# Differential-attention scores multiplied from 64 partitions each, in the two halves of TensorE's rows

**Profile.** How to read it: one execution, slowest core, us unless ns; L and a number is a source line. 1 busy time by engine, 2 the same in 40 slices (tenths; PEclk the granted TensorE clock), 3 DMA queues, 4 the chain that set the end, 5 groups by cost and what they waited for, 6 DMA issues and landing times.

```text
span 2529.4 us, 45585 instructions; the slowest of 8 cores (2523.5 to 2529.4 us)
## 1 busy us (share of the span) xinstructions
PE 2412.5 (95%) x18109; PEld 1593.0 (63%) x18160; DVE 1235.8 (49%) x2162; ACT 900.7 (36%) x1285; POOL 134.7 (5%) x223
## 2 busy tenths in 40 slices
PE   3889999899999999999999999999999999999995
PEld 1334446577777777666666666666666666666664
DVE  3545457344444444344333335664466356536644
ACT  2332211378788877312111337320122012102232
POOL 0000002000000000000000000000000000000011
PEclk8899999999999999999999999999999999999998
DMA  9220412100001000265655740444344444554435
GB/s 215 89 88 3 67 34 47 32 9 9 9 9 34 9 6 2 51 127 90 114 102 122 155 85 2 75 76 87 64 76 85 75 68 77 89 87 77 76 63 134
DMA packets 38655, 171.94 MB, mean 68 GB/s; under 512 B 3760, under 2 KB 11312, under 8 KB 29872
## 3 DMA queue, kind: packets, MB, share of 16 engines
q0 software_dynamic: 28656, 131.94, 30.5%
q1 hardware_dynamic: 9792, 37.08, 4.9%
HBM read 292.53 MB, written 8.40 MB: 119 GB/s over the span
## 4 chain that ended last, share of the span: by engine, by line
PE 93%; DMA 3%; DVE 1%; issue 1%; ACT 1%; DVEq 0%; SPq 0%; ACTq 0%
PE ps L809 24%; PE ps L821 12%; PE ps L687 9%; PE ps L629 8%; PE ps L477 7%; PE ps L602 5%; PE ps L706 4%; PE ps L694 4%; PE ps L443 4%; DMA xst<-xkv 3%; PE ps L610 2%; PE ps L612 2%; PE ps L545 1%; PE ps L574 1%; PE ps L414 1%; PE ps L718 1%
## 5 line engine op out<-in xcount | busy, mean ns | idle before, releaser
L809 PE MATMUL ps<-h,wslg 128*128 128x342 bf16 (+1 forms) x4224 | 615.8, 308 | 0.0
L809 PEld LDWEIGHTS ps<-h,wslg 128*128 128x128 bf16 x4224 | 409.7, 97 | 205.1
L985 ACT ACTIVATE pT<-ps 128x768 bf16<-128x768 f32 (+1 forms) x576 | 417.8, 739 | 80.7 <-PE ps L612 42.2
L1107 ACT ACTIVATE cbuf<-ubuf,cst 128x1025 f32<-128x1025 f32 x88 | 109.3, 1242 | 550.9 <-DVE ubuf L1139 550.9
L821 PE MATMUL ps<-aT,wslg 128*128 128x342 bf16 (+3 forms) x1848 | 270.0, 308 | 0.0
L821 PEld LDWEIGHTS ps<-aT,wslg 128*128 128x128 bf16 x1848 | 179.1, 97 | 89.8
L687 PE MATMUL ps<-hA,wslg 128*128 128x342 bf16 (+1 forms) x1440 | 224.2, 308 | 0.0
L629 PE MATMUL ps<-dv,pT 128*128 128x129 bf16 (+1 forms) x2304 | 195.4, 221 | 1.6
L629 PEld LDWEIGHTS ps<-dv,pT 128*128 128x128 bf16 (+1 forms) x2304 | 158.0, 105 | 43.1 <-issue 11.3
L687 PEld LDWEIGHTS ps<-hA,wslg 128*128 128x128 bf16 x1440 | 139.6, 97 | 69.4
L602 PE MATMUL ps<-dqm,dk 128*128 128x384 bf16 (+1 forms) x768 | 175.4, 310 | 5.0 <-DVE cqn L1314 3.8
(11 more groups left out here) (241 smaller groups left out, 2743.0 us busy)
## 6 DMA issues: line engine op xcount, KB each, us to landing
wslg<-wflat POOLq DMA_DIRECT2D x103, 512.0 KB, 6.2
wslg<-wflat POOLq DMA_DIRECT2D x23, 1024.0 KB, 12.9
wslg<-wflat POOLq DMA_DIRECT2D x28, 704.0 KB, 7.4
xst<-xkv SPq DMA_DIRECT2D x16, 1024.0 KB, 10.1
wsl<-wflat POOLq DMA_DIRECT2D x11, 1024.0 KB, 10.2
xa<-xq SPq DMA_DIRECT2D x2, 2050.0 KB, 17.5
xb<-xq SPq DMA_DIRECT2D x2, 2050.0 KB, 16.6
wxkv<-wflat POOLq DMA_DIRECT2D x4, 1024.0 KB, 20.9
```

What stands on the lines that cost most here:

```text
L809: m = pe.matmul(ps[:, b, 0:n], lhsT=wv[:, kc, :], rhs=h3[:, kc, c0:c0 + n], start=kc == 0, stop=kc == KC - 1)
L985: act.activation(out=pT[:, u % 4, :, 0:n], in_=ps[:, u % 2 * 2:u % 2 * 2 + 2, 0:n], func=AF.Exp, scale=float(64.0 ** -0.5 if kind == "d" e ...
```

**Timings so far.**

- time, median of 3 runs: 2539.25 us (2529.72 to 2550.69)
- profiled execution: its time / span of its slowest core: 2530.92 us / 2529.4 us
- TensorE matmuls busy: 2412.5 us, 95% of the span
- TensorE weight loads busy: 1593.0 us, 63%
- VectorE busy: 1235.8 us, 49%
- ScalarE busy: 900.7 us, 36%
- chain that ended last: PE 93%, DMA 3%, DVE 1%, ACT 1%
- of it, score matmuls of the differential units (L602): 5%
- of it, value matmuls (L629): 8%
- granted TensorE clock, the cores' means: 0.983 to 0.984
- window 950 to 980 us: TensorE / ScalarE busy: 29.57 / 24.39 us of 30, granted clock 1.00

**Computes.**

```python
DIFF_HEADS = 8; DIFF_HEAD_DIM = 64; SEQ = 2048
def diff_attention(q, k, v, lam):       # q, k: (b, s, heads, 2, 64); v: (b, s, heads, 128)
    scale = DIFF_HEAD_DIM ** -0.5
    ...
        s = jnp.einsum('bqhcd,bkhcd->bhcqk', qb, k)
        p = jax.nn.softmax(s.astype(jnp.float32) * scale, axis=-1)
        a = (p[:, :, 0] - lam * p[:, :, 1]).astype(v.dtype)
        return jnp.einsum('bhqk,bkhd->bqhd', a, v)
```

**Patch.** The score matmuls of a differential unit read only the component's own 64 partitions of `dk` and `dqm`: 0 to 63 for component 0, 64 to 127 for component 1. Their outputs, 128 keys by 384 or 257 queries in two banks, are as before, and so are the zeros, the waits and the order of the instructions.

```diff
                     if kind == "d":
                         pw.wait_ge(POOL.sem, POOL.at("dqm_zero"))
                         pw.wait_ge(DVE.sem, DVE.at("rope", R_DQ + h * 3 + 2))
-                        m = pe.matmul(ps[:, b, 0:n], lhsT=dk[:, h, p * 128:(p + 1) * 128], rhs=dqm[:, h, a, c0:c0 + n],
+                        rows = slice(a * 64, a * 64 + 64)
+                        m = pe.matmul(ps[:, b, 0:n], lhsT=dk[rows, h, p * 128:(p + 1) * 128], rhs=dqm[rows, h, a, c0:c0 + n],
                                       start=True, stop=True)
```

**Forecast.** The prediction took TensorE to bound the attention: 77 us for shape changes plus 12 us for second weight loads less 55 us for overlap gave 34 us added, forecasting 2572 us, range 2490 to 2612.

**Outcome.** Change in run time: +0.56%.

The kernel after takes 2547.6 us (median), the kernel before in the same comparison 2531.1 us; the ratio is 1.0056, 95% interval 1.0044 to 1.0069. The change makes the kernel about 15 us slower: 14 us by the ratio, 14.8 us between the two profiled spans, 16.5 us between the medians. The median of three runs from which the prediction started, 2539.25 us, lay 8 us above the 2531.1 us of the larger comparison.

The account below looks back on a forecast made before the run.

Parts of the forecast that it names:

- TensorE bounds the attention: Attention stretch, about 488 to 1031 us: TensorE is the limit, busy 99%; ScalarE's exponentials idle 30.3 us waiting for score matmuls.
- the two half-depth score matmuls would run side by side: Differential units' score pairs: streaming together saves half of each pair, 256 x 0.16 us + 128 x 0.11 us = 55 us.
- going from full-depth matmuls to 64 rows and back: Around each differential score pair: changing to the small shape and back costs 0.20 us in 384 units, 77 us.
- The way to the other side: Price comes from the small matmul's 64 columns, so row switches are free: about 50 us saved, 2489 us; no separate chance.
- The forecast for no overlap and the price paid: Score pairs do not stream together and the shape switch is paid as well: 2620 us; no separate chance given.
- a second weight load that nothing hides: Each differential score pair: the second weight load, not hidden, adds an estimated 0.03 us, 12 us in all.
- all of it on the path: Attention: the whole net 34 us added on TensorE reaches the kernel's time.
- a unit of 0.88 us: Attention: ScalarE's 0.81 us exponential, against TensorE's unit of about 0.88 us, would let most of the 55 us saving through.

**Why the prediction was right in its direction and wrong in its size.**

**What held.** The forecast was that TensorE bounds the attention, that the two half-depth score matmuls would run side by side and save 0.16 us a unit of 384 queries and 0.11 us a unit of 257 (55 us in all), and that going from full-depth matmuls to 64 rows and back would cost more than that. All three are shown. With both components read from the same half, so that the pair goes one after the other, the kernel took about 55 us more than with the halves. The price of the way in and back was taken from one 64 x 64 matmul of the kernel before as 0.20 us. It is 0.20 to 0.21 us for the 64-row shape with 128 columns too: 0.10 us ahead of the pair and 0.10 to 0.11 us behind it. That the price of the narrow matmul would carry over was a guess that came true, as no row of the kernel before had a matmul of 64 rows and 128 columns. The way to the other side that the prediction named, that the small matmul's price came from its 64 columns, is ruled out by this. The forecast for no overlap and the price paid, 2620 us, isn't the sum of its terms (2539 + 77 + 12 is 2628).

**The main cause of the slowdown.** Every differential unit changes TensorE from 128-row to 64-row matmuls and back, at 0.20 us for the round trip whatever is inside, and the overlap inside gives back only one stream of 384 or 257 columns, 0.16 or 0.11 us. So a unit of 384 queries became about 0.05 us longer and one of 257 queries 0.10 us. One 64-row score matmul with no partner cost the whole kernel 64 us; a second 64-row pair behind the first added only its stream, 0.17 us a pair, and no second price. With the halves in the units of 384 queries alone the loss shrank to a ratio of 1.0025, from 1.0056.

The Trainium skill, "TensorEngine Tiling (Array Packing)", section "Key Properties", says that changing the tiling mode, as opposed to the tile, drains TensorE. The traces agree as far as they reach: where full depth follows full depth the load starts 0.05 us ahead of its matmul; at a change it starts with it, and 0.10 us is lost. Whether the drain itself takes that time or only the load behind it, no run tells.

**First step that failed, a term too large.** The prediction's sum was 77 us for the changes of shape, less 55 us for the overlap, plus 0.03 us a pair, 12 us, for a second weight load that nothing hides. It isn't there: in the trace of the kernel after the loads of both halves lie within the same 0.10 us. Without the term the sum would have been 22 us, 2561 us from the 2539 us median it started from. That median was itself 8 us above the 2531.1 us of the larger comparison, which is a third of the distance between the forecast 2572 us and the measured 2547.6 us.

The Trainium skill, "TensorE: Matmul & The Clock Gate", section "Part 3: Packing small matmuls — row/col tiling", says that tiles in different row groups load and multiply at the same time, their starts some 4 ns apart. The trace agrees: the two matmuls of a pair start 3 to 4 ns apart, and the pair lasts 0.34 us where one such matmul lasts 0.33.

**Second step that failed, "all of it on the path".** The prediction let every unit hand on all that TensorE pays. By the unit times above that is 256 x 0.05 + 128 x 0.10 = 26 us. The attention grew by 15 us (1.95 us in most of the 8 heads). About 11 us didn't arrive, as the distances between the score pairs of successive units show:

- In one unit of each head TensorE waited 0.62 us for VectorE before, and 0.20 us after. That alone took 4 us over 8 heads. VectorE's chain for the finished group of queries sets this moment, and TensorE now comes to it later. When the side work that met the wait was moved two units on, in the kernel before, its time didn't change (ratio 0.9998), and the wait came back as 0.56 us for an exponential that ScalarE had held up behind the same VectorE chain.
- The three units of each head with a 64 x 64 rotation matmul had a round trip already; entering it from 64-row scores in place of full ones costs 0.10 us once more, not 0.20. The 16 of them with 384 queries came out 0.06 us shorter than before in place of 0.05 us longer, and the 8 with 257 queries as long as before in place of 0.10 us longer: about 2.5 us in all.
- In four of the units of each head with 384 queries and no side work, the halves also removed a wait: about 2.7 us. A score pair goes into the two banks that the exponential two units earlier has read. In the kernel before, four pairs in a row start 0.144 us after the end of that exponential, the shortest such distance in the trace, so they had waited for it. Each of their exponentials starts 0.58 to 0.59 us after its pair and takes 0.81 us, so the round through the banks takes 1.54 us for two units, 0.77 us each, where TensorE's own work is 0.67 us. In the kernel after, the pair runs side by side and its exponential starts 0.44 us after it. The round is 0.70 us a unit then, under TensorE's own 0.72 us, and the pairs start 0.18 to 0.30 us after the exponential. The unit takes what TensorE needs, 0.72 us, in place of 0.70 to 0.84 us. No run isolated this.
- The rest, some 1.5 us, lies in three other units of each head, and its cause stays open.

The timelines of both kernels show the third point, behind the second rotation's copy in head 7. Before:

```profile
982.25 4.57 ACT L985 ACTIVATE pT<-ps 128x768 bf16<-128x768 f32 x6
...
983.88 0.49 PE L602 MATMUL ps<-dqm,dk 128*128 128x384 bf16 x2
984.20 0.50 PE L629 MATMUL ps<-dv,pT 128*128 128x129 bf16 x6
984.72 0.49 PE L602 MATMUL ps<-dqm,dk 128*128 128x384 bf16 x2
985.04 0.50 PE L629 MATMUL ps<-dv,pT 128*128 128x129 bf16 x6
985.42 0.49 PE L602 MATMUL ps<-dqm,dk 128*128 128x384 bf16 x2
```

After, with the rotation (L556) of the second point behind them:

```profile
996.07 4.47 ACT L986 ACTIVATE pT<-ps 128x768 bf16<-128x768 f32 x6
...
997.86 0.34 PE L603 MATMUL ps<-dqm,dk 64*128 64x384 bf16 x2
998.13 0.51 PE L630 MATMUL ps<-dv,pT 128*128 128x129 bf16 x6
998.58 0.34 PE L603 MATMUL ps<-dqm,dk 64*128 64x384 bf16 x2
998.85 0.51 PE L630 MATMUL ps<-dv,pT 128*128 128x129 bf16 x6
999.29 0.34 PE L603 MATMUL ps<-dqm,dk 64*128 64x384 bf16 x2
999.56 0.35 PE L556 MATMUL ps<-qpa,cmat 64*64 64x384 bf16 x1
999.84 0.51 PE L630 MATMUL ps<-dv,pT 128*128 128x129 bf16 x6
```

The six exponentials take 4.47 us in the slower kernel and 4.57 us in the faster one. An average that says "99% busy" hid such places: 1% of the 543 us of the attention is 5 us, and the wait for a bank before 984.72 doesn't show as idle time of TensorE, because the matmuls' ends are modelled and reach across it. The prediction compared the exponential's 0.81 us with a unit of 0.88 us. That is the median unit with a key projection; the units without side work are shorter, and there the round through the banks counts, not the exponential alone.

**What followed for the estimate.** A term that isn't there (12 us) and a path taken as bare everywhere (11 us) made 34 us out of 15; the price itself was a trifle low (22 us net where the units show 26). The change therefore stayed within 1%, which the prediction had given 0.15, and not over it, which it had given 0.60. The direction and the cause were read rightly from one matmul of the kernel before.

**What to carry to other kernels.**

Splitting a half-depth product over the two halves of TensorE's rows pays only if the stream saved in one visit is longer than the round trip, here 0.20 us. By the 0.16 us for 384 columns at a granted clock of 1.00 that is an estimated 480 to 490 columns. Since a second pair right behind the first paid no second price, several half-depth pairs behind each other, before going back to full depth, should pay, as far as PSUM banks and the engine behind them allow; no run here tried that. The price could be read in advance here from a small matmul that already stood between full ones. And a cost spread over hundreds of units must be laid against each unit's own limit: where another engine paces even a few of them per head, part of it disappears.

**What the runs showed of the hardware that was not expected.**

- Two 64-row weight loads for different halves take 0.10 us together, as long as one alone, and the two matmuls start 3 to 4 ns apart (0.34 us for both, 0.33 for one).
- A second pair behind the first costs 0.17 us, the bare stream: between 64-row matmuls the loads are hidden again. This holds even when both matmuls of a pair use the same half: the second load starts 0.16 us ahead of its matmul, and the pair lasts 0.50 us as full ones do (0.49).
- The changes of shape cost about 0.10 us each, and between 64 x 128 and 64 x 64 it is one more of them: the unit with the rotation has three changes now where it had two (999.29 to 999.56 to 999.84 us, 0.27 and 0.28 us where a stream of 384 columns is 0.16).
- Overlapping the two score matmuls also lets ScalarE start earlier: its exponential starts 0.44 us after the pair in place of 0.58 to 0.59.
